# Convolution feed-forward: up-projection pairs by seven block products, gated product on GpSimd, joined VectorE operations

## The chip, the cores and the metric

The kernel runs on one core of one Trainium2 chip. The metric is the time of one execution on the device, in microseconds, as the median over several runs. The profile is one further execution, recorded by the hardware profiler. TensorE (PE) does the matrix products, VectorE (DVE) and GpSimd (POOL) elementwise work, ScalarE (ACT) activations and copies, and SyncE (SP) issues the transfers that bring weights from memory.

## The reference

Two transformer blocks of two layers each run one after the other on a sequence of 512 tokens with 1024 channels, in float32. The change touches the feed-forward part of the second block, which runs twice:

```python
def conv_ffn(h, w_up, conv_w, conv_b, w_down):      # h: 512 x 1024, w_up: 1024 x 5632, w_down: 2816 x 1024
    u = h @ w_up
    u = causal_depthwise_conv(u, conv_w, width=3) + conv_b
    a, gate = jnp.split(u, 2, axis=-1)
    return (jax.nn.silu(gate) * a) @ w_down
```

In front of it stands a root-mean-square norm over the channels with a gain, and its result is added to the residual x.

## The kernel before

Activations lie transposed in SBUF: 128 channels on the partitions, 512 tokens along them, so a tensor of 1024 channels is 8 tiles of 128 x 512. A weight tile ("ring tile") is 128 x 1024 float32 and gives 128 output channels: 8 blocks of 128 x 128, one for each input tile. Every product is made of three matmuls on rounded operands: each float32 number is split into a rounded part H (hi) and the remainder L (lo), and weight-hi x activation-H, weight-hi x activation-L and weight-lo x activation-H are summed in PSUM (`three`, lines 687 to 689). A tile is thus 24 matmuls of 512 columns.

The weight stream is a ring of four slots in SBUF (`raw`, `hi`, `lo`). SP loads a tile into a slot as soon as `lo_ready` says that the slot's former tile was split. `tick` on ScalarE (line 1547) rounds `raw` to `hi` (its activation is line 1557), and `tick` on VectorE (line 2170) subtracts to `lo` (line 2181). Each engine has its own instruction stream, written out in program order; semaphores couple them, and a wait holds up everything behind it on its engine.

The feed-forward works in three slabs of 8, 8 and 6 mid tiles (`SLABS`). A slab of n has n pairs of up tiles (tile a and tile gate of the same channels, alternating in the stream) and then 8 down tiles, which multiply the n mid tiles and are added to x. TensorE's part is `conv_ffn` at line 1209: `tiles_T(2 * n, yH, yL, ...)` and `tiles_T(8, midH, midL, ..., peel=True)`. The peeled form (`first_T`, lines 719 to 723) takes the first three tiles together, input tile by input tile, so that it can start before the last input is there.

For each up tile, VectorE (line 2817 onwards) multiplies the PSUM bank by the row factor of the norm (`st[:, s] = pb[:, s] * rows`, line 2839), then does its `tick`, then waits for ScalarE, which has scaled the result by the last tap and added the bias (line 1953), and adds the other two taps (lines 2855 and 2857). After a pair's taps ScalarE makes the silu of the gate tile (line 1938), VectorE multiplies the two tiles (line 2831), ScalarE rounds the product to `midH` (line 1956), and VectorE subtracts to `midL` (line 2848). GpSimd adds up the squares for the norms (`sum_all`, line 517) and is otherwise idle in this part.

The feed-forward of the first block already has the form that the change brings here, in `fast_group` (line 987). Two adjacent output tiles by 8 input tiles by 512 tokens are seen as a 2 x 2 by 2 x 2 block product (halves of the channels, halves of the tokens). It is made of seven products of half-size blocks instead of eight, each product 12 matmuls of 256 columns (line 1002). GpSimd forms the four needed sums of weight blocks (`weight_sums`, lines 556 to 562: three extra operands and one that replaces a block in the ring), and once a layer the sums of token blocks (`token_sums`, lines 536 to 543). ScalarE rounds the three extra operands (line 1684), VectorE subtracts (line 2433, and 2431 for the ring's own two tiles). TensorE makes four products, waits until ScalarE has copied out the first two partial sums, and then adds three products into the banks.

Of the kernel before, what the change touches and what calls it, by code (L numbers as in the profile page):

```python
# [7 lines left out]
F32 = mybir.dt.float32  # L8
# [3 lines left out]
ALU = mybir.AluOpType  # L12
# [18 lines left out]
FAST_SLABS, FAST_GROUPS = (1, 2, 3), 4  # L31

# [68 lines left out]
def build(nc, stream, first, xT, crow, pos, consts, decay, tables, ws, bs, vec2, wf, outT):  # L101
    with ExitStack() as ctx:
# [31 lines left out]
        scr = sb("scr", [P, 1280])  # L134
        cst = sb("cst", [P, C_ALL])
# [18 lines left out]
        zT = tab[:, 0:S]  # L154
        rows = tab[:, S:2 * S]
# [135 lines left out]
        fast_at = lambda l, j, g: (l * len(FAST_SLABS) + j - 1) * FAST_GROUPS + g  # L291
        gain2 = sb("gain2", [P, 8])
# [193 lines left out]
        def _(pool):  # L486
# [59 lines left out]
            def weight_sums(l, j, g):  # L546

                n, q = (l + 1) * LAYER_TILES - 64 + 16 * j + 2 * g, g % 2
                s0, s1 = 2 * q, 2 * q + 1
                a11, a12, a21, a22 = raw[:, s0, 0:S], raw[:, s0, S:2 * S], raw[:, s1, 0:S], raw[:, s1, S:2 * S]  # L550
                e2, e3, e4 = (act3[:, e_at(q, i)] for i in (2, 3, 4))
                pool.wait_ge(landed[s0], 16 * (n // RING + 1))
                pool.wait_ge(landed[s1], 16 * (n // RING + 1))
                if fast_at(l, j, g) >= 2:
                    pool.wait_ge(p_full, 5 * (fast_at(l, j, g) - 1))
# [7 lines left out]
                pool.drain().then_inc(w_sums, 1)  # L563

# [65 lines left out]
            sum_all(split=True)  # L630
            sum_all()
# [39 lines left out]
            sum_all(split=True)  # L671
            sum_last()
# [3 lines left out]
        def _(pe):  # L676
# [309 lines left out]

            def fast_group(l, j, g):

                at, q = fast_at(l, j, g), g % 2
                s0, s1, d0 = 2 * q, 2 * q + 1, 4 + 2 * q  # L990
                one_sum, other_sum = pb[:, s0, 0:256], pb[:, s1, 0:256]
                quarter = lambda k, t: (hH[:, KH[k], TH[t]], hL[:, KH[k], TH[t]])
                ring_part = lambda s, k: [w[:, s, k * S:(k + 1) * S] for w in (hi, lo)]
                extra = lambda i: (halved[:, eH_at(q, i)], halved[:, e_at(q, i)])

                def product(out, weights, tokens, first=True):

                    (wH, wL), (aH, aL) = weights, tokens
                    for k in range(4):
                        w = slice(k * P, (k + 1) * P)  # L1000
                        for n, (wP, aP) in enumerate(((wH, aH), (wH, aL), (wL, aH))):
                            ins = pe.matmul(out, wP[:, w], aP[:, k], start=first and k == n == 0, stop=k == 3 and n == 2,  # L1002
                                            skip_group_check=not first)
                    return ins

                pe.wait_ge(lo_ready, tiles.next())
                pe.wait_ge(bank_free, banks.next(2))
                product(one_sum, ring_part(s0, 0), quarter(0, 0)).then_inc(p_full, 1)
                pe.wait_ge(lo_ready, tiles.next())
                if j == 1 and g == 0:  # L1010
                    pe.wait_ge(t_lo, l + 1)
                product(other_sum, ring_part(s1, 0), (tokH[1], tokL[1])).then_inc(p_full, 1)
                if g >= 2:
                    pe.wait_ge(y_ready, y_k.value() + 2 * (g - 1))
                product(pb[:, d0, 0:256], ring_part(s0, 1), quarter(1, 0)).then_inc(tile_done, 1)
                product(pb[:, d0 + 1, 0:256], ring_part(s1, 1), (tokH[4], tokL[4])).then_inc(tile_done, 1)
                pe.wait_ge(e_lo, at + 1)
                pe.wait_ge(p_kept, 3 * at + 1)
                product(one_sum, extra(2), (tokH[2], tokL[2]), False).then_inc(p_full, 1)
                pe.wait_ge(p_kept, 3 * at + 2)  # L1020
                product(other_sum, extra(4), quarter(1, 1), False).then_inc(p_full, 1)
                pe.wait_ge(p_kept, 3 * at + 3)
                product(one_sum, extra(3), (tokH[3], tokL[3]), False).then_inc(p_full, 1)
# [185 lines left out]
            def conv_ffn(mean_at, last=False):  # L1209
                h0 = h_k.value()  # L1210
                h_k.next(8)
                for j, n in enumerate(SLABS):
                    if j == 0:
                        tiles_T(2 * n, yH, yL, (h_ready, h0), peel=True, between={mean_at: late_mean})
                    else:
                        tiles_T(2 * n, yH, yL, None)
# [171 lines left out]
            conv_ffn(4)  # L1388
# [145 lines left out]
            conv_ffn(5, last=True)  # L1534
# [5 lines left out]
        def _(act):  # L1540
# [386 lines left out]

            def conv_ffn(layer):

                wide_rows()  # L1930
                first = 0
                for j, n in enumerate(SLABS):

# [6 lines left out]
                    if j:  # L1940
                        tick(0)
                    for i in range(2 * n):
                        s, m = i % RING, i // 2
                        done.next()
                        if i + 1 < 2 * n:
                            tick((i + 1) % RING)
                        if i % 2 == 0 and m:
                            gate(m - 1)
                        ch = first + m + i % 2 * (FF2 // P)
# [4 lines left out]
                        if i % 2 == 0 and m:  # L1954
                            act.wait_ge(product, pr.next())
                            act.activation(midH[:, m - 1], A[:, 2 * (m - 1) % RING], ACT.Copy).then_inc(product_hi, 1)
# [189 lines left out]
        def _(dve):  # L2146
# [670 lines left out]
            def conv_ffn(layer):  # L2817
# [7 lines left out]
                for j, n in enumerate(SLABS):  # L2825
# [7 lines left out]
                    if j:  # L2833
                        tick(0)
# [416 lines left out]
```

## Time and profile before

| | us |
|---|---|
| median of 3 runs | 3203.16 |
| lowest and highest run | 3202.86, 3203.87 |
| span of the profiled execution, first to last instruction | 3201.8 |
| PE busy | 3186.1 |
| DVE busy | 1969.6 |
| ACT busy | 1271.3 |
| POOL busy | 404.6 |

The profiled execution's own time is known by its span; the runs lie 1.1 to 2.1 us above that span. The two feed-forwards with convolution start at 2194.02 and 2832.68 us of the span. Busy times are sums over the instructions of an engine, and a matmul's duration in the timeline (0.39 or 0.28 us) is longer than the distance to the next one, because matmuls are pipelined: what one costs is read from the distance between starts.

### The profile page before, as it was taken

What the parts mean: (1) busy time and instruction counts of PE and PEld (TensorE: products, weight loads), DVE (VectorE), ACT (ScalarE), POOL (GpSimd) and SP (SyncE); (2) the same over time, 40 slices, a digit from 0 to 9 for tenths busy, and PEclk for the clock granted to TensorE, in tenths of its full rate; (3) what the DMA queues carried; (4) which work ended last, traced back from release to release, by engine and by line L of the source; (5) the groups of instructions that cost most, each with busy time, mean ns of one, the idle gap of its engine ahead of it and who ended that gap; (6) DMA issues with size and microseconds to landing.
All of it is one profiled execution on the core that took longest, in us unless ns stands there. A gap on an engine that the chain in (4) does not pass through costs nothing.

```text
span 3201.8 us, 44978 instructions
## 1 busy us (share of the span) xinstructions
PE 3186.1 (100%) x16214; PEld 2672.4 (83%) x16214; DVE 1969.6 (62%) x2804; ACT 1271.3 (40%) x1734; POOL 404.6 (13%) x356
## 2 busy tenths in 40 slices
PE   9999999999999999999999999999999999999998
PEld 7788888889998788888889998768888888888887
DVE  8455567585557455557585555666665744585656
ACT  4433333334453433343334453254332523553423
POOL 2100000124221100000124221051000101320001
PEclk9999999999999999999999999999999999999999
DMA  7146324423323156324423322203222322122222
GB/s 267 67 167 206 126 94 167 140 92 106 106 99 106 55 169 208 121 98 166 142 87 106 106 99 83 86 21 112 99 99 93 105 99 92 47 85 100 92 99 79
DMA packets 100037, 359.24 MB, mean 112 GB/s; under 512 B 11056, under 2 KB 13360, under 8 KB 99760
## 3 DMA queue, kind: packets, MB, share of 16 engines
q1 hardware_dynamic: 98960, 354.08, 32.3%
q0 software_dynamic: 928, 3.17, 0.3%
q8 instruction: 94, 1.54, 0.2%
q14 instruction: 55, 0.45, 0.0%
HBM read 355.11 MB, written 2.10 MB: 112 GB/s over the span
## 4 chain that ended last, share of the span: by engine, by line
PE 94%; DVE 2%; POOLq 1%; issue 1%; ACT 1%; DVEq 1%; DMA 0%; ACTq 0%; SPq 0%; POOL 0%
PE pb L687 21%; PE pb L688 21%; PE pb L689 21%; PE pb L1002 6%; PE pb L719 2%; PE pb L720 2%; PE pb L723 2%; PE pb L759 2%; PE pb L757 2%; PE pb L758 2%; PE pb L1110 1%; PE pb L1485 1%; PE pb L1486 1%; PE pb L1487 1%; PE pb L978 1%
## 5 line engine op out<-in xcount | busy, mean ns | idle before, releaser
L1557 ACT ACTIVATE hi<-raw 128x1024 fp32r<-128x1024 f32 x500 | 524.8, 1056 | 850.0 <-PE pb L689 543.5
L2181 DVE TENSOR_TENSOR lo<-raw,hi 128x1024 fp32r<-128x1024 f32 (+1 forms) x500 | 617.6, 1241 | 330.1 <-ACT hi L1557 304.3
L687 PE MATMUL pb<-yH,hi 128*128 128x512 f32 (+1 forms) x1664 | 644.2, 387 | 0.0
L688 PE MATMUL pb<-yL,hi 128*128 128x512 f32 (+1 forms) x1664 | 644.0, 387 | 0.0
L689 PE MATMUL pb<-yH,lo 128*128 128x512 f32 (+1 forms) x1664 | 643.9, 387 | 0.0
L687 PE MATMUL pb<-hH,hi 128*128 128x512 f32 x1128 | 440.5, 391 | 0.0
L688 PE MATMUL pb<-hL,hi 128*128 128x512 f32 x1128 | 439.0, 389 | 0.0
L689 PE MATMUL pb<-hH,lo 128*128 128x512 f32 x1128 | 438.9, 389 | 0.0
L687 PEld LDWEIGHTS pb<-yH,hi 128*128 128x128 f32 x1664 | 312.5, 188 | 63.6
L689 PEld LDWEIGHTS pb<-yH,lo 128*128 128x128 f32 x1664 | 312.4, 188 | 63.5
L688 PEld LDWEIGHTS pb<-yL,hi 128*128 128x128 f32 x1664 | 312.5, 188 | 63.4
L689 PEld LDWEIGHTS pb<-hH,lo 128*128 128x128 f32 x1128 | 211.7, 188 | 44.2
L687 PEld LDWEIGHTS pb<-hH,hi 128*128 128x128 f32 x1128 | 211.8, 188 | 43.5
L688 PEld LDWEIGHTS pb<-hL,hi 128*128 128x128 f32 x1128 | 211.8, 188 | 43.2
L1570 ACT ACTIVATE st<-pb 128x512 f32<-128x512 f32 x128 | 76.7, 599 | 318.8 <-PE pb L689 312.6
L494 POOL TENSOR_TENSOR act<-act 128x512 f32<-128x512 f32 x15 | 27.3, 1822 | 995.2 <-ACT act L1624 995.2
L687 PE MATMUL pb<-halved,hi 128*128 128x512 f32 (+1 forms) x414 | 151.0, 365 | 0.0
L688 PE MATMUL pb<-halved,hi 128*128 128x512 f32 (+1 forms) x414 | 150.4, 363 | 0.0
L689 PE MATMUL pb<-halved,lo 128*128 128x512 f32 (+1 forms) x414 | 150.4, 363 | 0.0
L2160 DVE CUSTOM_DVE_ANT_0 raw<-raw,pb 128x1024 f32<-128x1024 f32 x96 | 112.3, 1219 | 33.3 <-ACT st L1570 21.0
L2839 DVE TENSOR_TENSOR st<-pb,tab 128x512 f32<-128x512 f32 x88 | 60.9, 692 | 76.2 <-PE pb L689 66.8
L757 PE MATMUL pb<-hi,hH 128*128 128x512 f32 x256 | 99.8, 390 | 0.0
(486 smaller groups left out, 5237.5 us busy)
## 6 DMA issues: line engine op xcount, KB each, us to landing
raw<-stream SPq DMA_DIRECT2D x648, 512.0 KB, 3.3
yF<-first SPq DMA_DIRECT2D x8, 512.0 KB, 12.0
act<-first SPq DMA_DIRECT2D x8, 512.0 KB, 16.5
x<-xT SPq DMA_DIRECT2D x4, 512.0 KB, 7.6
outT<-act SPq DMA_DIRECT2D x7, 256.0 KB, 2.2
act<-crow POOLq DMA_DIRECT2D x2, 512.0 KB, 5.6
tab<-decay SPq DMA_DIRECT2D x1, 1024.0 KB, 7.8
scr<-ws POOLq DMA_DIRECT2D x2, 256.0 KB, 3.1
```

Of the source, the lines that this page charges most:

```text
L687: pe.matmul(out, whi, ahi, start=first, stop=False)
L688: pe.matmul(out, whi, alo, start=False, stop=False)
L689: return pe.matmul(out, wlo, ahi, start=False, stop=last)
L719: pe.matmul(pb[:, s], hi[:, s, w], aH[:, k], start=k == 0, stop=False)
L720: pe.matmul(pb[:, s], lo[:, s, w], aH[:, k], start=False, stop=False)
L723: ins = pe.matmul(pb[:, s], hi[:, s, w], aL[:, k], start=False, stop=k == ks - 1)
L757: pe.matmul(pb[:, t], aH[:, k, a], hi[:, s, w], start=k == 0, stop=False)
L1002: ins = pe.matmul(out, wP[:, w], aP[:, k], start=first and k == n == 0, stop=k == 3 and n == 2, skip_group_check=not first)
L1557: act.activation(hi[:, s], raw[:, s], ACT.Copy).then_inc(hi_ready, 1)
L1570: act.activation(st[:, s:s + 1], pb[:, b:b + 1], func, bias=bias, scale=scale).then_inc(bank_free, 1)
L2160: dve.tensor_tensor_reduce(w, w, c_all, 1.0, 0.0, ALU.mult, ALU.add, m).then_inc(lo_ready, 1)
L2181: dve.tensor_tensor(lo[:, s, 0:width], raw[:, s, 0:width], hi[:, s, 0:width].bitcast(F32), ALU.subtract).then_inc(lo_ready, 1)
```

## The change

Of the up pairs, the last 4 of the first slab and all 8 and 6 of the others (`CONV_FAST`) go by the seven-product form. `seven_products` is the former `fast_group` with its banks, operands and waits as arguments, and `conv_group` calls it. Around it:

- GpSimd gets `conv_pairs`. It makes the token sums once a layer (`conv_tokens`), then for each pair the four weight sums (`four_sums`, the body of the former `weight_sums`), and the gated product and its remainder of the pair before the last.
- ScalarE rounds the two ring tiles and the three extra operands of the next pair (`conv_hi`), copies four partial results of the current one, and does the gate and the rounding of the pair before.
- VectorE makes both ring remainders of a pair in one operation of 2048 elements (`conv_lo`), the remainder of the three extra operands (`conv_sum_lo`), two additions out of PSUM, one multiply by the row factor over both tiles, and the taps of both.
- The two table slices `zT` and `rows` change places, a scratch of six tiles (`ext`) is new, and the scratch for GpSimd's DMA descriptors is set to 4096.

```diff
+CONV_FAST = (4, 8, 6)
...
-        zT = tab[:, 0:S]
-        rows = tab[:, S:2 * S]
+        zT = tab[:, S:2 * S]
+        rows = tab[:, 0:S]
...
+            def four_sums(at, n, sums):
...
                 pool.wait_ge(landed[s0], 16 * (n // RING + 1))
                 pool.wait_ge(landed[s1], 16 * (n // RING + 1))
+                if at >= 2:
+                    pool.wait_ge(p_full, 5 * (at - 1))
                 pool.tensor_tensor(e3, a11, a21, ALU.subtract)
                 pool.drain()
                 pool.tensor_tensor(a21, a21, a22, ALU.add)
...
+            def conv_tokens(layer):
+
+                for k in range(4):
+                    a, b = ext[:, 2 * (k % 2)], ext[:, 2 * (k % 2) + 1]
+                    t1, t2, t3, t4 = (c_raw_token(i)[:, k] for i in (1, 2, 3, 4))
+                    pool.tensor_scalar(a, x[:, k], v2[:, W_FFN + 8 * layer + k:W_FFN + 8 * layer + k + 1], None, ALU.mult)
+                    pool.tensor_scalar(b, x[:, k + 4], v2[:, W_FFN + 8 * layer + k + 4:W_FFN + 8 * layer + k + 5], None,
+                                       ALU.mult)
+                    pool.drain()
+                    pool.tensor_tensor(t1, a[:, TH[1]], a[:, TH[0]], ALU.subtract)
+                    pool.tensor_tensor(t3, b[:, TH[1]], a[:, TH[1]], ALU.subtract)
+                    pool.drain()
+                    pool.tensor_tensor(t2, b[:, TH[1]], t1, ALU.subtract)
+                    pool.drain()
+                    pool.tensor_tensor(t4, b[:, TH[0]], t2, ALU.subtract)
+                    pool.drain()
+                pool.sem_inc(t_sums, 1)
...
+                    def product_of(m):
+
+                        pool.wait_ge(gated, layer * sum(SLABS) + sum(SLABS[:j]) + m + 1)
+                        p = A[:, 2 * m % RING]
+                        pool.tensor_tensor(p, p, A[:, 2 * m % RING + 1], ALU.mult)
+                        pool.drain().then_inc(product, 1)
+                        pool.wait_ge(product_hi, layer * (sum(SLABS) - 3) + sum(SLABS[:j]) - j + m + 1)
+                        pool.tensor_tensor(midL[:, m], p, midH[:, m].bitcast(F32), ALU.subtract)
+                        pool.drain().then_inc(y_ready, 1)
+
+                    sums_of(first)
+                    for m in range(first, n):
+                        if m + 1 < n:
+                            sums_of(m + 1)
+                        if m:
+                            product_of(m - 1)
...
+                    for m in range(n - CONV_FAST[j], n):
+                        conv_group(layer, j, m)
...
+                    for m in range(plain, n):
+                        q = m % 2
+                        s0, s1 = 2 * q, 2 * q + 1
+                        keep(m, 0, c_kept(q, 0), 4 + 2 * q)
+                        if m + 1 < n:
+                            conv_hi(layer, j, m + 1, 0)
...
+                        keep(m, 1, st[:, s1, TH[1]], s1)
+                        if m + 1 < n:
+                            conv_hi(layer, j, m + 1, 1)
...
+                        if m:
+                            gate(m - 1)
+                        act.wait_ge(tile_done, done.next(2))
+                        act.activation(st[:, s1, TH[0]], pb[:, 5 + 2 * q, TH[0]], ACT.Copy).then_inc(p_kept, 1)
+                        keep(m, 2, c_kept(q, 1), 4 + 2 * q)
+                        if m + 1 < n:
+                            conv_hi(layer, j, m + 1, 2)
...
+                        if m:
+                            product_rounded(m - 1)
+                        if m >= 2:
+                            act.wait_ge(y_ready, c_mid(layer, j, m - 1))
+                        step(m, 0)
+                        step(m, 1)
...
+            def conv_lo(layer, j, m):
...
+                dve.wait_ge(hi_ready, split.next(2))
+                dve.wait_ge(w_sums, at + 1)
+                dve.tensor_tensor(lo[:, s], raw[:, s], hi[:, s].bitcast(F32), ALU.subtract).then_inc(lo_ready, 2)
+
+            def conv_sum_lo(layer, j, m):
+
+                dve.wait_ge(e_hi, c_at(layer, j, m) + 1)
+                dve.tensor_tensor(c_sumL(m % 2), c_sum(m % 2), c_sumH(m % 2).bitcast(F32), ALU.subtract).then_inc(e_lo, 1)
...
+                    for m in range(plain, n):
+                        at, q = c_at(layer, j, m), m % 2
+                        s0, s1 = 2 * q, 2 * q + 1
+                        if m + 1 < n:
+                            conv_lo(layer, j, m + 1)
...
+                        dve.wait_ge(p_kept, c_kept_at(at) + 4)
+                        dve.wait_ge(tile_done, done.next(2))
+                        dve.wait_ge(p_full, 5 * at + 4)
+                        u = st[:, s0]
+                        dve.tensor_tensor(u.rearrange("p (t s) -> p t s", t=2), pb[:, s0:s1 + 1, 0:256],
+                                          scr[:, q * S:(q + 1) * S].rearrange("p (t s) -> p t s", t=2), ALU.add)
+                        if m + 1 < n:
+                            conv_sum_lo(layer, j, m + 1)
...
+                        dve.wait_ge(p_full, 5 * at + 5)
+                        xs, u = pb[:, 4 + 2 * q, 0:256], st[:, s1]
+                        xx = bass.AP(xs.tensor, xs.offset, [xs.ap[0], (0, 2), (1, 256)])
+                        both = u.rearrange("p (t s) -> p t s", t=2)
+                        dve.tensor_tensor(both, xx, both, ALU.add).then_inc(bank_free, 2)
+                        dve.drain()
+                        u = st[:, s0:s1 + 1]
+                        dve.tensor_tensor(u, u, rows.rearrange("p (a s) -> p a s", a=1).to_broadcast([P, 2, S]), ALU.mult)
+                        dve.drain().then_inc(u_ready, 2)
+                        drained.next(2)
+                        taps(m, 0)
+                        taps(m, 1)
...
-    nc = bacc.Bacc("TRN2", target_bir_lowering=False, num_devices=1)
+    nc = bacc.Bacc("TRN2", target_bir_lowering=False, num_devices=1, dynamic_dma_scratch_size=4096)
```

In the first slab of a layer ScalarE waits for the token sums at its fifth plain tile (`i == RING`), rounds them, and rounds the first group's weights at the sixth and seventh. VectorE makes the token remainders at the sixth, the ring remainders of the first group at the seventh and those of its extra operands at the eighth.

## Rows read from the trace of the kernel before

**Rows 1.** The page: busy time by engine, the granted clock in 40 slices, one transfer row.

```profile
PE 3186.1 (100%) x16214; PEld 2672.4 (83%) x16214; DVE 1969.6 (62%) x2804; ACT 1271.3 (40%) x1734; POOL 404.6 (13%) x356
...
PEclk9999999999999999999999999999999999999999
...
raw<-stream SPq DMA_DIRECT2D x648, 512.0 KB, 3.3
```

**Rows 2.** Timeline of PE, up tiles: start, duration, line, operands, count, idle before.

```profile
2221.72 0.39 PE L687 MATMUL pb<-yH,hi 128*128 128x512 f32 x1
...
2232.60 0.39 PE L687 MATMUL pb<-yH,hi 128*128 128x512 f32 x1
```

**Rows 3.** Timeline of PE, first matmuls of two neighbouring seven-product groups.

```profile
728.47 0.28 PE L1002 MATMUL pb<-hH,hi 128*128 128x256 f32 x1
...
738.54 0.28 PE L1002 MATMUL pb<-hH,hi 128*128 128x256 f32 x1
```

**Rows 4.** Timeline of DVE over one up pair in the convolution.

```profile
2227.11 0.69 DVE L2839 TENSOR_TENSOR st<-pb,tab 128x512 f32<-128x512 f32 x1
2227.94 1.23 DVE L2181 TENSOR_TENSOR lo<-raw,hi 128x1024 fp32r<-128x1024 f32 x1
2229.08 0.69 DVE L2831 TENSOR_TENSOR act<-act 128x512 f32<-128x512 f32 x1
2229.89 0.75 DVE L2855 SCALAR_TENSOR_TENSOR act<-st,v,act 128x511 f32<-128x511 f32 x1
...
2236.02 0.69 DVE L2839 TENSOR_TENSOR st<-pb,tab 128x512 f32<-128x512 f32 x1
```

**Rows 5.** Timeline of ACT beside it.

```profile
2224.13 1.05 ACT L1557 ACTIVATE hi<-raw 128x1024 fp32r<-128x1024 f32 x1
2227.05 0.63 ACT L1938 ACTIVATE act<-act 128x512 f32<-128x512 f32 x1 [1.88 <-DVEq L2858]
2227.88 0.82 ACT L1953 ACTIVATE act<-st,v 128x512 f32<-128x512 f32 x1 [0.20 <-DVEq L2840]
```

**Rows 6.** Line 2433 alone: count, least, median and greatest ns.

```profile
L2433 DVE TENSOR_TENSOR halved<-act,halved x24: 1751/1752/2845, 729.6 to 1884.9; 128x1536 fp32r<-128x1536 f32 x24
```

**Rows 7.** Timeline of DVE, 726 to 732 us.

```profile
726.18 3.46 DVE L2431 TENSOR_TENSOR lo<-raw,hi 128x1024 fp32r<-128x1024 f32 x2 [4.54 <-POOLq L563]
729.56 2.84 DVE L2433 TENSOR_TENSOR halved<-act,halved 128x1536 fp32r<-128x1536 f32 x1
```

**Rows 8.** Timeline of POOL, 726 to 734 us.

```profile
726.26 2.30 POOL L556 TENSOR_TENSOR act<-raw 128x512 f32<-128x512 f32 x1 [0.24 <-issue]
728.70 2.09 POOL L558 TENSOR_TENSOR raw<-raw 128x512 f32<-128x512 f32 x1
730.96 2.60 POOL L560 TENSOR_TENSOR act<-raw 128x512 f32<-128x512 f32 x1 [0.18 <-issue]
```

**Rows 9.** Timeline of DVE, two places where POOL works too.

```profile
720.24 1.41 DVE L2447 SCALAR_TENSOR_TENSOR x<-pb,mod,x 128x512 f32<-128x512 f32 x2
...
2174.40 1.78 DVE L2290 SCALAR_TENSOR_TENSOR yL<-x,v,yH 128x512 fp32r<-128x512 f32 x1
```

**Rows 10.** Timeline of POOL at the same two places.

```profile
720.40 1.29 POOL L556 TENSOR_TENSOR act<-raw 128x512 f32<-128x512 f32 x1 [16.45 <-DVE halved L2420]
...
2174.24 1.39 POOL L522 TENSOR_TENSOR act<-act 128x512 f32<-128x512 f32 x1 [0.85 <-ACT act L1611]
```

**Rows 11.** Lines 643 and 498 alone, on POOL: least, median and greatest ns.

```profile
L643 POOL TENSOR_SCALAR st<-tab,cst x20: 594/602/1976, 2688.4 to 2738.2; 128x128 f32<-128x128 f32 x16, 128x256 f32<-128x256 f32 x4
L643 POOL TENSOR_SCALAR scr<-tab,cst x4: 916/920/924, 2691.5 to 2736.8; 128x256 f32<-128x256 f32 x4
...
L498 POOL TENSOR_TENSOR act<-act x9: 739/741/1718, 630.3 to 1601.5; 128x256 f32<-128x256 f32 x9
```

**Rows 12.** Timeline of POOL, last work before the first convolution's up tiles.

```profile
2198.45 1.44 POOL L529 TENSOR_TENSOR halved<-act,halved 128x512 fp32r<-128x512 f32 x1 [0.80 <-ACT halved L1751]
```

**Rows 13.** One stretch: length, busy PE, PEld, DVE, ACT, POOL, clock, DMA.

```profile
3180.00:3201.00 21.00, 13.46 (x103) 12.50 (x101) 11.33 (x26) 4.29 (x10) 3.24 (x4) 0.89 0.30 100
```

More of the change, by code:

```diff
@@ L134, in build @@
         scr = sb("scr", [P, 1280])
+        with nc.sbuf_tensor("extR", [P, 6, S], F32R) as extR:
+            pass
+        ext = sb("ext", [P, 6, S])
         cst = sb("cst", [P, C_ALL])
@@ L630, in _ @@
             sum_all(split=True)
+            conv_pairs(0)
             sum_all()
@@ L671, in _ @@
             sum_all(split=True)
+            conv_pairs(1)
             sum_last()
@@ L985, in first_tiles_halved, with product_of @@
                 tile_T(3, hH, hL)
+            ring_part = lambda s, k: [w[:, s, k * S:(k + 1) * S] for w in (hi, lo)]
+            def product_of(out, weights, tokens, first=True):
+                (wH, wL), (aH, aL) = weights, tokens
+                for k in range(4):
+                    w = slice(k * P, (k + 1) * P)
+                    for n, (wP, aP) in enumerate(((wH, aH), (wH, aL), (wL, aH))):
+                        ins = pe.matmul(out, wP[:, w], aP[:, k], start=first and k == n == 0, stop=k == 3 and n == 2,
+                                        skip_group_check=not first)
+                return ins
@@ L987, in fast_group @@
             def fast_group(l, j, g):
                 at, q = fast_at(l, j, g), g % 2
[L990 to L1021, printed above, removed]
@@ L1206, in _, with conv_ffn @@
                 y_k.next(8)
-            def conv_ffn(mean_at, last=False):
+            def conv_ffn(layer, mean_at, last=False):
                 h0 = h_k.value()
@@ L1533, in _ @@
                 ins.then_inc(tile_done, 1)
-            conv_ffn(5, last=True)
+            conv_ffn(1, 5, last=True)
             final_mean(1)
@@ L1938, in gate, with step @@
                         act.activation(A[:, s], A[:, s], ACT.Silu).then_inc(gated, 1)
[L1940 to L1949, printed above, removed]
+                    def step(m, i):
+                        s = 2 * m % RING + i
+                        ch = first + m + i * (FF2 // P)
                         w, b = (v2[:, a + layer * k * UP + ch:a + layer * k * UP + ch + 1] for a, k in (
@@ L1957, in conv_ffn @@
                     gate(n - 1)
-                    first += n
                     if j < len(SLABS) - 1:
-                        tiles_T(8, lambda i, s: None, uses_st=False)
+                        for k in range(KT):
+                            if k < 5:
+                                tick(k % RING)
+                            elif k == 6:
+                                for part in range(3):
+                                    conv_hi(layer, j + 1, 0, part)
+                            act.wait_ge(tile_done, done.next())
```

198 lines of the change are left out of this document (160 added, 38 removed).

## The prediction

> **What bounds the kernel now.** I read the page first: TensorE is busy for all of the span at an unthrottled clock, VectorE for 62%, GpSimd for 13% [rows 1]. So the time is TensorE's instruction stream, and an edit pays only if it shortens that stream and nothing else falls behind it. Next the timeline of TensorE inside the convolution block: the tile that starts at 2221.72 is followed two tiles later by the one at 2232.60 [rows 2]. A pair of up tiles costs 10.88 us for 48 matmuls, no gaps. The first transformer's slabs already use the seven-product form: one group starts at 728.47, the next at 738.54, so 84 matmuls of 256 columns cost 10.07 us [rows 3]. 18 pairs a layer (4, 8 and 6 of the slabs) and two layers make 36 pairs, and TensorE alone would win 36 x 0.81 = 29 us.
>
> Then I read what the other engines must do in 10.07 us. The timeline of VectorE over a pair in which it was catching up shows its own pace: the multiply by the row factor starts at 2227.11 and the same one of the next pair at 2236.02, so 8.91 us without a wait [rows 4]. That is 2 us under the pair's 10.88.
>
> **VectorE after the change, by itself.** Pitches from [rows 4]: an instruction with a drain behind it takes 0.83 (row factor, each tap), one without it its duration less about 0.08 (2227.94 plus 1.23, next at 2229.08). Of a pair after the change:
> - both remainders in one operation of 2048 elements. 1024 take 1.23 [rows 4], 1536 take 1.75 [rows 6], so 2048 extrapolate to 2.28, pitch 2.20. Two separate ones were 2.28: this edit wins 0.1.
> - the remainder of the three weight sums, 1536 elements: pitch 1.67, new.
> - two additions out of PSUM, 0.61 and (with the drain) 0.83, new; 512 elements out of PSUM take 0.69 [rows 4].
> - the row factor over both tiles, 1024 elements, 1.22. Its cover goes: before, a remainder of 1.23 stood between the row factor and the first tap and hid ScalarE's scaling, which starts 0.08 after its input and takes 0.82 [rows 5]. Now nothing stands there, so VectorE waits 0.95 until the first tap: 2.17 in all.
> - four taps, 4 x 0.83 = 3.34.
> - the gated product and its remainder (0.81 + 0.80) go to GpSimd.
>
> Sum 2.20 + 1.67 + 0.61 + 0.83 + 2.17 + 3.34 = 10.82 us. That is already over the 10.07 of the products and no better than the 10.88 of today. Bounds: 10.0 if the wait for ScalarE could be filled, 11.3 if nothing overlaps.
>
> **GpSimd beside it.** It gets six two-input operations of 512 elements a pair: four weight sums, the product, its remainder. One alone takes 1.29 (at 720.40, where VectorE reads PSUM [rows 9, 10]). But they don't run beside VectorE. At 726 us both want to work: VectorE's two remainders take 3.46, where two of 1.23 overlapped by 0.08 would take 2.38, and the next takes 2.84 for 1.75 [rows 6, 7], and GpSimd's three take 2.30, 2.09 and 2.60 for 1.3 [rows 8]. The starts and ends interlock: GpSimd ends at 728.56, VectorE at 729.64, GpSimd at 730.79, VectorE at 732.40, GpSimd at 733.56. That is strict alternation: 730.79 - 729.64 = 1.15 us for an operation of GpSimd, 729.64 - 728.56 = 1.08 for a remainder of 1.22 (0.14 of its startup lies under the other), and 2.84 - 1.75 = 1.09 lost to VectorE each time. A tap-like operation with two SBUF inputs does it too: 1.78 at 2174.40 against 0.75, under a GpSimd addition of 1.39. One that reads PSUM and one SBUF tensor doesn't: 1.41 for two at 720.24, with GpSimd at its 1.29 [rows 9, 10].
>
> So I price the pair by that shared resource. VectorE's seven operations with two SBUF inputs hold it for 2.28 + 1.75 + 1.22 + 3.00 = 8.25, less 0.14 of startup each = 7.3; GpSimd's six for 6 x 1.15 = 6.9: 14.2 us. Laid out in order from the addition that closes pair m, it comes out the same. Row factor to 2.05; first weight sum runs in the wait for ScalarE, to 3.20; tap, sum, tap, sum, tap, sum, tap alternate to 9.1; the remainders to 11.5; GpSimd's product to 12.65 while VectorE adds out of PSUM; remainder of the sums to 14.25; GpSimd's last waits and ends at 15.4, where the next round has just begun. **T = 14.2 us a pair.** Lower end 10.8 (every GpSimd operation falls into a gap of VectorE), upper end 10.8 + 6 x 1.09 = 17.4 (none does). I take 14.2, since it needs no luck: a saturated resource and a chain that agree.
>
> The Trainium skill (SBUF — State Buffer, "Who interferes with whom") says that a VectorE instruction with two SBUF inputs contends with a GpSimd instruction that reads SBUF, and that whichever issues first holds the shared pair for the whole instruction. By that rule the pair is rival (c) below; the trace agrees on who collides, and with 1.15 for 1.29 shows a slightly smaller price.
>
> **ScalarE** gains four small copies and the rounding of the sums a pair, and stays under 9 of 14 us. Its order matters once: in pair m the last copies stand behind the gate of pair m-1, which waits for the taps, so the seventh product waits too. With taps at 9.1, gate 0.63 [rows 5] and two copies, it can start at about 10.8 and ends at 12.3, before VectorE needs it at 14.2: hidden. SP's transfers into the ring are issued as both remainders finish, as before, two at a time; a load then has a round of over 10 us, and the page's median from issue to landing is 3.3 [rows 1]. The smaller DMA scratch and the exchange of two table slices cost nothing I can see in the rows; at most GpSimd's few own DMAs wait by a microsecond.
>
> **Per slab** of n such pairs. Rounds n - 2 are full (14.2 against 10.88, +3.3). The last has no weight sums and has ring remainders instead: 10.8 - 3.87 + 3.42 = 10.4, and with the product's two operations in the way about 12.0, +1.1. The first group's latency replaces a pair's, about 0. Slabs: n = 4: 7.7; n = 8: 20.9; n = 6: 14.3. Together 42.9 a layer. The first three down tiles take one mid tile every 2.04 us (nine matmuls of 0.227, [rows 2]), and the last mid tile is ready some 9 us after its closing addition against 10 to 14: hidden.
>
> **Token sums, once a layer.** GpSimd starts them when it has finished the norm's sum at 2199.9 [rows 12]. Per k: two scalings of 512 elements (0.60 for 128 and 0.92 for 256 [rows 11], so 1.56), four 256-wide operations at 0.74, drains: 6.7, in all 27 us if alone, to 2227. From 2210.6 VectorE works too, and the alternation stretches it by some 10, to 2236. At its fifth tile ScalarE waits for them in order; then four token roundings (4.2), gate, scaling, VectorE's taps, four token remainders (4.6), taps, row factor, remainders of the group: 18.4 uncontended, 19.5 taken. The first group starts at 2255.5 instead of 2238.04 (three tiles of 5.44 after 2221.72 in [rows 2]): 17.5 lost, and 2.4 for VectorE's backlog: 19.9 a layer. Bounds 5 and 30.
>
> **Sum.** 2 x (42.9 + 19.9) = +125.6 us on the profiled span of 3201.8, so 3327.4. The median of the runs, 3203.2, lies 1.4 above the span: forecast **3329 us**.
>
> **Rivals.**
> (a) *No collision in steady state*: GpSimd's operations fall into VectorE's gaps. T = 10.82, pairs about even, token sums 2 x 10: 3223. For it: 2.9 us of gaps a pair. Against: 6.9 us must fit there.
> (b) *Faster, TensorE stays the bound*: VectorE keeps 10.07, which needs both no collision and a filled wait for ScalarE; it decides at VectorE's round crossing 10.07. Gain 29 less small token losses: 3179. Against: 10.82 already without GpSimd.
> (c) *Blocking at full length*: nothing of a startup overlaps, so T = 8.25 + 6 x 1.29 = 16.0; 12 full rounds a layer cost 1.8 more each: 3329 + 2 x 12 x 1.8 = 3372. For it: gaps may be missed. Against: the interlocked starts above.
> (d) *TensorE's clock falls*. It would be busy 10.07 of 14.2, 71%. At 13.46 of 21 us the granted clock was 0.89 [rows 13]. Held at its lower level (1.2 of 2.4 GHz) a group takes 20.1, over VectorE's round: 3329 + 2 x 12 x 5.9 = 3471. Against: 0.89 is near the upper level, and a part of a slower TensorE hides under VectorE's 14.2. The Trainium skill (TensorE: Matmul & The Clock Gate, "The HAM clock gate") says that the chip's default is the throttled clock and that activity releases it; by that rule this rival happens if the idle parts are long enough.
>
> **Chances.** Forecast 68% (own range 3280 to 3360), (a) 12%, (b) 4%, (c) 12%, (d) 4%. Range for 8 in 10: 3230 to 3390. A change under 0.2% (6 us) can't be told from none. Faster 5% ((b) and a sliver of (a)), same 4%, slower 91%.
>
> **What would show it.** In the new profile: starts of neighbouring groups 14.2 apart in the slab of eight (10.9: (a); 10.07: (b)); VectorE's share near full in these slabs with taps of 1.8 instead of 0.75; GpSimd's sums near 2 us instead of 1.3; TensorE idle some 4 us a pair, released by a remainder on VectorE; a hole of about 17 us before the first group of each layer, ending on the token chain. I am wrong if GpSimd's 512-wide operations stay at 1.3 with VectorE's at their old durations.

## The result, and the profile after

The changed kernel takes 3338.9 us (median of 4 runs, 3337.4 to 3339.2), the kernel before 3203.3 in runs on the same chip: ratio 1.042, 95% interval 1.041 to 1.044. It is slower by 135.6 us; the profiled execution has a span of 3337.5 against 3201.8, a difference of 135.7. The forecast was 3329, the range 3230 to 3390.

The page of the changed kernel, busy time by engine and TensorE's granted clock in 40 slices, to be read against [rows 1]:

```profile
PE 3206.5 (96%) x17510; PEld 2747.1 (82%) x17510; DVE 2141.7 (64%) x2784; ACT 1367.2 (41%) x1922; POOL 841.8 (25%) x612
...
PEclk9999999999999999999999999999999999989999
```

TensorE had no idle time before and now has 4%. VectorE's share went up by only two points, though it is the new bound: its share is a mean over the whole span, and the pairs that changed are about a sixth of it. The timeline of VectorE over two rounds in the first slab of eight shows the bound. Columns are start, duration, engine, line, operation and operands, count, and the idle time before with what ended it. It answers to [rows 4] (before, VectorE's own pace was 8.91 us a pair):

```profile
2422.32 1.54 DVE L3072 TENSOR_TENSOR st<-st,tab 128x1024 f32<-128x1024 f32 x1
...
2436.60 1.53 DVE L3072 TENSOR_TENSOR st<-st,tab 128x1024 f32<-128x1024 f32 x1
2439.11 0.75 DVE L3014 SCALAR_TENSOR_TENSOR act<-st,v,act 128x511 f32<-128x511 f32 x1 [0.97 <-ACT act L2051]
2439.93 1.63 DVE L3016 SCALAR_TENSOR_TENSOR act<-st,v,act 128x510 f32<-128x510 f32 x1
2441.64 1.63 DVE L3014 SCALAR_TENSOR_TENSOR act<-st,v,act 128x511 f32<-128x511 f32 x1
2443.34 1.60 DVE L3016 SCALAR_TENSOR_TENSOR act<-st,v,act 128x510 f32<-128x510 f32 x1
2445.16 2.29 DVE L2984 TENSOR_TENSOR lo<-raw,hi 128x2048 fp32r<-128x2048 f32 x1 [0.21 <-issue]
2447.37 0.68 DVE L3059 TENSOR_TENSOR st<-pb,scr 128x512 f32<-128x512 f32 x1
2447.97 2.24 DVE L2989 TENSOR_TENSOR halved<-act,tabR 128x1536 fp32r<-128x1536 f32 x1
2450.13 0.68 DVE L3069 TENSOR_TENSOR st<-pb,st 128x512 f32<-128x512 f32 x1
2450.90 1.54 DVE L3072 TENSOR_TENSOR st<-st,tab 128x1024 f32<-128x1024 f32 x1
```

From one row factor to the next are 14.28 and 14.30 us, with no wait in them but the 0.97 for ScalarE's scaling and 0.21 of issue. The same engine's round was 10.82 by itself in the prediction, and the difference stands in the durations: three taps take 1.62 instead of 0.75 (+0.87 each), the remainder of the sums 2.24 instead of 1.75 (+0.49), the row factor 1.54 instead of 1.23 (+0.31). 10.82 + 2.61 + 0.49 + 0.31 = 14.23. The two additions that read PSUM kept their 0.68. GpSimd in the same stretch, which answers to [rows 8, 10]:

```profile
2439.44 1.57 POOL L581 TENSOR_TENSOR raw<-raw 128x512 f32<-128x512 f32 x1
2441.20 1.53 POOL L583 TENSOR_TENSOR act<-raw 128x512 f32<-128x512 f32 x1 [0.18 <-issue]
2442.87 1.53 POOL L585 TENSOR_TENSOR act<-raw,act 128x512 f32<-128x512 f32 x1
2445.72 2.88 POOL L621 TENSOR_TENSOR act<-act 128x512 f32<-128x512 f32 x1 [1.31 <-ACT act L2042]
2449.39 1.98 POOL L624 TENSOR_TENSOR halved<-act,halved 128x512 fp32r<-128x512 f32 x1 [0.79 <-ACT halved L2056]
```

Ends lie between ends again: a sum ends at 2441.01, a tap at 2441.56, a sum at 2442.73, a tap at 2443.27, a sum at 2444.40, a tap at 2444.94. The product starts beside the joint remainder (2445.16 to 2447.45), waits for it, and ends 1.15 after it, at 2448.60. That 1.15 is the number from which the prediction priced the pair.

The page of waits names what TensorE waited for (total, times, longest):

```profile
PE pb L1066 <- ACT scr L2061: 65.8, 33, 2.9
PE pb L1066 <- DVE lo L2984: 34.4, 2, 19.1
PE pb L790 <- DVE st L3069: 13.1, 6, 2.2
```

The first row is the seventh product once in each of the 24 full rounds, for 1.6 to 2.9 us, waiting for ScalarE's last copy, which stands behind the gate, and nine shorter waits of 0.3 to 0.8. The second is the two holes before the first group of each layer. The third stands at the end of each slab. Together they are 113 us of idle TensorE. The rest is busy time: TensorE is busy for 20 us more than before, though its products are 29 us less work, so part of them ran slower: the mean granted clock of the span fell from 0.999 to 0.983. The clock by window (length, busy PE, PEld, DVE, ACT, POOL, granted clock, DMA share, GB/s):

```profile
2403.00:2418.00 15.00, 13.39 (x87) 13.19 (x88) 13.50 (x10) 7.46 (x12) 12.16 (x7) 0.79 0.20 70
2418.00:2432.00 14.00, 10.26 (x85) 9.88 (x83) 12.50 (x10) 6.84 (x12) 11.16 (x7) 1.00 0.21 76
...
2464.00:2468.00 4.00, 4.00 (x12) 3.10 (x12) 2.81 (x5) 1.52 (x2) 0.00 (x0) 0.60 0.28 109
```

At a granted clock of 1.00 TensorE was idle for 3.7 us of 14, at 0.79 for 1.6 us of 15. The row factors there lie 14.67, 14.33 and 14.28 us apart, so at most 0.4 us of the slower matmuls reached the time inside the slab.

**Where the 136 us are.** The distance between the first matmuls of two stages, before and after (for the slab of eight, before 2325.08 to 2412.12; after, 2353.63 to 2459.47):

| stage of a layer | first layer | second layer | predicted |
|---|---|---|---|
| start of the convolution to the first group | +15.4 | +19.2 | +17.5 |
| pairs of the slabs of 4, 8, 6 | +7.8, +18.8, +11.6 | +8.0, +18.4, +11.6 | +7.7, +20.9, +14.3, and 2.4 of backlog |
| first three down tiles of the three slabs | +12.0 | +12.0 | 0 |
| sum | 65.8 | 69.3 | 62.8 |

With 0.7 ahead of the first convolution that is 135.8; the other stages kept their lengths within 0.1. The second layer is counted from its first matmul, at 2830.42 us before and 2896.78 after; the 2832.68 given above is that of its second input tile.

### The profile page after: what moved, and what is told of

The parts are those of the page before. It is cut to its first block, busy times and chain, and to the rows that moved or that the text cites. A ratio compares the mean times of both kernels' runs of the same rounds, so it can differ in the third digit from the quotient of the medians.

```text
span 3337.5 us, 48048 instructions
## 1 busy us (share of the span) xinstructions
PE 3206.5 (96%) x17510; PEld 2747.1 (82%) x17510; DVE 2141.7 (64%) x2784; ACT 1367.2 (41%) x1922; POOL 841.8 (25%) x612
## 4 chain that ended last, share of the span: by engine, by line
PE 78%; DVE 9%; issue 3%; POOLq 3%; DVEq 2%; ACT 2%; DMA 1%; POOL 1%; SPq 0%; ACTq 0%
PE pb L758 16%; PE pb L760 16%; PE pb L759 16%; PE pb L1066 9%; DVE act L3016 2%; DVE act L3014 2%; PE pb L790 2%; PE pb L794 2%; PE pb L828 2%; PE pb L830 2%; PE pb L829 2%; PE pb L791 2%; DVEq L3070 2%; DVE st L3072 1%; PE pb L1200 1%
## 5 line engine op out<-in xcount | busy, mean ns | idle before, releaser
L2340 DVE TENSOR_TENSOR lo<-raw,hi 128x1024 fp32r<-128x1024 f32 (+1 forms) x428 | 540.1, 1270 | 292.4 <-ACT hi L1647 268.5
L758 PE MATMUL pb<-yH,hi 128*128 128x512 f32 (+1 forms) x1088 | 420.2, 386 | 0.0
L759 PE MATMUL pb<-yL,hi 128*128 128x512 f32 (+1 forms) x1088 | 420.0, 386 | 0.0
L760 PE MATMUL pb<-yH,lo 128*128 128x512 f32 (+1 forms) x1088 | 419.9, 386 | 0.0
L759 PEld LDWEIGHTS pb<-yL,hi 128*128 128x128 f32 x1088 | 204.5, 188 | 41.0
L760 PEld LDWEIGHTS pb<-yH,lo 128*128 128x128 f32 x1088 | 204.4, 188 | 41.1
L758 PEld LDWEIGHTS pb<-yH,hi 128*128 128x128 f32 x1088 | 204.4, 188 | 41.0
L1066 PE MATMUL pb<-hH,hi 128*128 128x256 f32 x576 | 164.7, 286 | 0.0
L1066 PE MATMUL pb<-hL,hi 128*128 128x256 f32 x576 | 164.2, 285 | 0.0
L1066 PE MATMUL pb<-hH,lo 128*128 128x256 f32 x576 | 164.1, 285 | 0.0
```

Of the source, the lines that this page charges most:

```text
L758: pe.matmul(out, whi, ahi, start=first, stop=False)
L759: pe.matmul(out, whi, alo, start=False, stop=False)
L760: return pe.matmul(out, wlo, ahi, start=False, stop=last)
L2340: dve.tensor_tensor(lo[:, s, 0:width], raw[:, s, 0:width], hi[:, s, 0:width].bitcast(F32), ALU.subtract).then_inc(lo_ready, 1)
```

## The experiments

Each changes the new kernel or the one before. GpSimd's four weight sums, its gated product and that product's remainder are "the six operations". A run with fills leaves the filled sums or products out, so its output is not the right one and only its time is used. Ratios are to the kernel before, with 95% intervals; the two runs with a part of the six as fills and the one with the token sums as fills rest on two executions each.

**Without the reads of GpSimd's six operations.** All six fill the same outputs.

```
-                 pool.tensor_tensor(e3, a11, a21, ALU.subtract)
+                 pool.memset(e3, 0.0)
...
-                        pool.tensor_tensor(p, p, A[:, 2 * m % RING + 1], ALU.mult)
+                        pool.memset(p, 0.0)
```

> The changed kernel, with GpSimd's six operations a pair (four weight sums, gated product, its remainder) replaced by fills of the same outputs: it writes as much and reads nothing, so these results are not computed. Order, waits and all other engines' work are as changed. Theory (the shared read port of VectorE and GpSimd sets the round of 14.3 us): collisions go, taps take 0.75 instead of 1.63, the round falls to VectorE's own 10.8; 12 full rounds a layer x 3.5 and three last ones x 1.8 make 2 x 47 = 95 us, so about 3244. Rival A (the chain gate, ScalarE's copy, seventh product sets the round, whatever the port): the round stays 14.3, 3339. Rival B (VectorE falls below TensorE's 10.07): 3220 or less.

Measured: 3234.6, ratio 1.010 (1.008 to 1.011). VectorE's timeline in this kernel:

```profile
2374.02 1.22 DVE L3082 TENSOR_TENSOR st<-st,tab 128x1024 f32<-128x1024 f32 x1
2376.21 0.75 DVE L3024 SCALAR_TENSOR_TENSOR act<-st,v,act 128x511 f32<-128x511 f32 x1 [0.97 <-ACT act L2061]
...
2382.82 1.75 DVE L2999 TENSOR_TENSOR extR<-ext,extR 128x1536 fp32r<-128x1536 f32 x1
...
2385.26 1.23 DVE L3082 TENSOR_TENSOR st<-st,tab 128x1024 f32<-128x1024 f32 x1
...
2396.15 1.23 DVE L3082 TENSOR_TENSOR st<-st,tab 128x1024 f32<-128x1024 f32 x1
```

Every duration is back at its own, and the round is 10.9 us (five of the slab's seven took 10.84 to 10.90, one 11.24, the last 10.32). So 104 of the 136 us come with GpSimd's six reading operations. A fill is also shorter than they are (0.53 us against 1.29), so this run alone doesn't tell their reads from their length; the eighteen fills further down do. The step "VectorE by itself 10.82" is confirmed too: without a collision the pair is just as long as before the change, and the seven products win nothing.

**Only the product's two, and only the four sums, as fills.**

> The changed kernel with only the gated product and its remainder on GpSimd replaced by fills (not computed); the weight sums stay. Theory: their price on VectorE is 0.31 on the row factor and 0.49 on the remainder of the sums, 0.8 of 14.3, and more where the sums then fall under operations that read PSUM: round 12.5 to 13.6, 3320 to 3296. Rival (a count of the port's holders alone, 7.3 + 4 x 1.15 = 11.9): 3281. Rival A (the chain through ScalarE): 3339.

> The changed kernel with only the four weight sums on GpSimd replaced by fills (not computed); gated product and its remainder stay. Theory: three taps lose 0.88 each less, round about 11.6, 3339 - 24 x 2.7 = 3274. Rival A (the chain through ScalarE): 3339.

Measured: 3291.4 (1.027, 1.025 to 1.029) with the product's two as fills, rounds of 12.95 and a last one of 10.33; 3270.6 (1.021, 1.019 to 1.023) with the four sums as fills, rounds of 11.7 and a last one of 12.23. The second came within 4 us of its 3274; the first came out 4.6 below the range that the theory gave it, between that and the count by the port alone. From 14.3, two operations bring 1.35 and four bring 2.6: 0.65 to 0.68 us each, well under the 1.15 for which one holds the shared resource. The sum of the holders is a price only while they fill the round: with four of the six left it gives 11.9, and the round is 12.95, since the resource then stands idle where the order of the operations leaves gaps. The last round, which has no sums, is short or long by the product alone.

**The same load put on the kernel before.** Idle operations on a scratch of their own, after each gate:

```
+                for m in range(sum(SLABS) - 1):
+                    pool.wait_ge(gated, layer * sum(SLABS) + m + 1)
+                    for _ in range(6):
+                        pool.tensor_tensor(spare[:, 2], spare[:, 0], spare[:, 1], ALU.add)
+                        pool.drain()
```

Six additions; six fills; eighteen fills (`range(18)`); six multiplies by a constant, which read one tensor (`pool.tensor_scalar(spare[:, 2], spare[:, 0], 0.5, None, ALU.mult)`).

> The kernel before, with one thing added: after each gate in the convolution blocks GpSimd does six additions of 512 elements on a scratch of its own that nobody else reads or waits for (21 pairs a layer). Result and all dependencies of the others are as before. Theory (port): a pair's eight two-input operations of VectorE hold the port for 5.7 us and GpSimd's six for 6.9, 12.6 against TensorE's 10.88, so the kernel gets slower by waiting for VectorE: some 1.7 a pair less what the slabs' ends hide, +25 to +60 us, about 3248. Rival (GpSimd's operations find gaps in VectorE's stream, or the loss in the changed kernel comes from its longer chains): 3203 within 3.

> The same with six fills of 512 elements in the place of the six additions: GpSimd writes SBUF and reads nothing. Theory (only GpSimd's reads collide): VectorE's durations stay, 3203 within 3. Rival (any work of GpSimd on SBUF collides): VectorE's taps get longer than 0.75 and the time grows, 3210 or more.

> The kernel before, with 18 idle fills of 512 elements on GpSimd after each gate, on a scratch of its own: 18 x 0.53 = 9.5 us of GpSimd's time a pair, as much as six additions stretched by collisions would take. It controls the fills of six, which kept GpSimd busy for only 3.2 us a pair. Theory (reading operations contend, GpSimd's mere activity doesn't): 3203, within 3, and VectorE's durations unchanged. Rival (any long activity of GpSimd does it): VectorE's taps and remainders stretched, and a time near the 3310 of the six additions.

> The kernel before, with six idle operations of 512 elements on GpSimd after each gate that read one SBUF tensor (a multiply by a constant) instead of two. Theory A (what counts is that GpSimd's operation reads SBUF): VectorE's taps and remainders are stretched as by the additions of two inputs, and since one takes some 1.5 us instead of 1.3, the time is as long as theirs or longer: 3300 to 3335. Theory B (only operations with two inputs on both sides contend): no collision, 3203, within 3.

Measured: additions 3310.4, ratio 1.033 (1.032 to 1.035); six fills 3204.6, 1.0004 (0.9995 to 1.0014); eighteen fills 3204.8, 1.0005 (0.9995 to 1.0014); one input 3204.8, 1.0004 (0.9994 to 1.0013). The groups of instructions from 2230 to 2530 (count, busy us, mean ns), with the additions:

```profile
L552 POOL TENSOR_TENSOR spare<-spare 128x512 f32<-128x512 f32 x99 | 165.8, 1674 | 136.4 <-ACT act L1951 124.2 <-issue 0.9
L2868 DVE SCALAR_TENSOR_TENSOR act<-st,v,act 128x511 f32<-128x511 f32 x33 | 40.5, 1227 | 3.4
L2844 DVE TENSOR_TENSOR act<-act 128x512 f32<-128x512 f32 x16 | 26.2, 1635 | 1.5 <-ACT act L1951 1.5
L2852 DVE TENSOR_TENSOR st<-pb,tab 128x512 f32<-128x512 f32 x33 | 22.8, 691 | 15.2 <-PE pb L702 12.1 <-issue 0.5
```

with eighteen fills:

```profile
L552 POOL MEMSET spare<- 128x512 f32 x359 | 189.6, 528 | 111.2 <-ACT act L1951 67.7 <-issue 2.5
L2868 DVE SCALAR_TENSOR_TENSOR act<-st,v,act 128x511 f32<-128x511 f32 x40 | 30.0, 751 | 4.3
L2844 DVE TENSOR_TENSOR act<-act 128x512 f32<-128x512 f32 x21 | 14.4, 686 | 2.2 <-ACT act L1951 2.2
```

and with one input:

```profile
L552 POOL TENSOR_SCALAR spare<-spare 128x512 f32<-128x512 f32 x122 | 205.9, 1688 | 95.0 <-ACT act L1951 76.1 <-issue 18.9
L2868 DVE SCALAR_TENSOR_TENSOR act<-st,v,act 128x511 f32<-128x511 f32 x40 | 30.8, 769 | 4.3
L2870 DVE SCALAR_TENSOR_TENSOR act<-st,v,act 128x510 f32<-128x510 f32 x40 | 35.7, 891 | 3.2
L2844 DVE TENSOR_TENSOR act<-act 128x512 f32<-128x512 f32 x21 | 22.5, 1073 | 2.2 <-ACT act L1951 2.2
```

Six additions that nobody waits for cost the old kernel 107 us: VectorE's multiply goes from 0.69 to 1.64, its taps from 0.75 to 1.2 in the mean, and a pair of up tiles from 10.88 to 13.9 where VectorE is backlogged. So the collision alone is a sufficient cause; the new form of the product isn't needed for it. My 25 to 60 us was too little: I let most of it vanish in the 2 us of slack of a pair. The eighteen fills keep GpSimd as busy (189.6 us of 300) and change nothing, so it isn't that GpSimd runs, but that it reads.

The operation with one input met neither expectation: the time is that of no collision, but VectorE's durations are not. Its multiply grows by 0.39, the subtraction for `midL` by 0.23 (0.69 to 0.92), one of the two taps by 0.14, the other hardly: VectorE is busy for 213.0 of the 300 us instead of 192.7, 0.17 us for each operation of GpSimd, where an addition costs it 0.75 (the excess of five groups over their own durations, 74 us, by 99). That fits in the slack, so the time doesn't show it. GpSimd's operation itself is stretched, from 1.49 at the least to 2.50 us at the most, so part of the collision is paid there. The Trainium skill (SBUF — State Buffer, "Who interferes with whom") has a VectorE instruction with two SBUF inputs contend with any GpSimd instruction that reads SBUF, and says of VectorE's 2-port modes that whoever issues first holds the shared pair for the whole instruction. For a GpSimd operation with two inputs the runs agree on who collides, and it holds 1.15 of its 1.29 us; for one with one input they show a much smaller price for VectorE, and the measurement decides. How it comes about is not settled.

**Token sums as fills.** The sums of token blocks are filled instead of computed.

```
-                    pool.tensor_tensor(t1, a[:, TH[1]], a[:, TH[0]], ALU.subtract)
...
+                    for t in (t1, t2, t3, t4):
+                        pool.memset(t, 0.0)
```

> The changed kernel with the token sums of each layer replaced by fills of the same outputs (not computed). The two holes before the first group of a layer are 15.3 and 19.1 us. Theory (the holes end on the token chain, which GpSimd's 32 us of sums start): VectorE reaches its fifth tile at 2227 instead of 2231 and the chain behind it takes some 16 us: holes of about 5 each, 3339 - 24 = 3315. Rival (the hole is VectorE's own pile-up behind the fifth tile: token remainders, joint remainders): holes stay over 11, 3330 or more.

Measured: 3322.6, ratio 1.037 (1.035 to 1.039), between the two. The holes shrank from 15.28 and 19.08 to 9.45 and 8.53, not to 5. The changed kernel's TensorE at the two holes, then ScalarE and VectorE in the first:

```profile
2254.19 0.58 PE L1066 MATMUL pb<-yH,hi 128*128 128x256 f32 x1 [15.28 <-DVE lo L2984]
...
2960.26 0.58 PE L1066 MATMUL pb<-yH,hi 128*128 128x256 f32 x1 [19.08 <-DVE lo L2984]
...
2232.07 3.90 ACT L2071 ACTIVATE hH<-hF 128x1024 fp32r<-128x1024 f32 x4 [4.61 <-POOLq L603]
...
2242.72 5.77 DVE L3032 TENSOR_TENSOR hL<-hF,hH 128x1024 fp32r<-128x1024 f32 x4
...
2251.84 2.29 DVE L2984 TENSOR_TENSOR lo<-raw,hi 128x2048 fp32r<-128x2048 f32 x1 [0.24 <-issue]
```

With the fills ScalarE no longer waits 4.61 for GpSimd, but GpSimd's weight sums for the first group now come when VectorE works on plain tiles. VectorE and GpSimd there, in the kernel with the fills:

```profile
2222.86 1.58 DVE L3006 SCALAR_TENSOR_TENSOR act<-st,v,act 128x511 f32<-128x511 f32 x1
2224.53 1.61 DVE L3008 SCALAR_TENSOR_TENSOR act<-st,v,act 128x510 f32<-128x510 f32 x1
...
2222.34 1.56 POOL L581 TENSOR_TENSOR raw<-raw 128x512 f32<-128x512 f32 x1
```

So a collision that had been in the hole moved in front of it, and what is left is the chain of roundings, gate, taps, token remainders and joint remainder. I had put more than half of the hole on GpSimd's token sums; the runs put 5.8 us of 15.3 and 10.6 of 19.1 on them.

**The product and its remainder back on VectorE.**

```
+                        if m:
+                            multiplied(m - 1)
+                            dve.drain().then_inc(product, 1)
```

> The changed kernel with one part undone: gated product and its remainder of every pair are on VectorE again (between the ring remainders and the closing addition), GpSimd keeps the weight sums. The full computation. Theory (VectorE's own time plus what collides): VectorE's own round grows from 10.8 to 12.4, four weight sums are left to collide, two or three of them with taps: 14.2 to 15.1, 3337 to 3360. Rival (a count of the port's holders, 8.4 + 4.6 = 13.0): 3308. Rival (GpSimd's queue of six operations sets the round): 12.4, 3294.

Measured: 3350.8, ratio 1.046 (1.045 to 1.048), inside the theory's range. GpSimd is freed of two operations, but VectorE takes on two of 0.7 to 1.8 us, and the rounds of the slab of eight are uneven, 12.8 to 16.2, with a last one of 12.15. Both rivals (3308 and 3294) fall. Moving them to GpSimd was right, and worth 12 us.

**The two joint operations taken apart.** The row factor tile by tile (`for u in (st[:, s0], st[:, s1])`), and a pair's ring remainders as two operations (`for s in (2 * q, 2 * q + 1)`).

> The changed kernel with one part undone: the row factor is one operation for each tile again, so ScalarE's scaling of the first tile runs under the second operation. The full computation. By VectorE's own stream this saves the wait of 0.95 less one operation's start, 0.5 us a pair, 18 us in all: 3321 (the rival: a serial sum decides). Theory (the port is full, and the wait is where one weight sum ran for nothing): the round stays within 0.2 of 14.3, 3334 to 3344.

> The changed kernel with one edit undone: a pair's ring remainders are two VectorE operations of 1024 elements instead of one of 2048. Theory (what counts is the time for which the shared resource is held): two operations cost 2 x 1.22 against 2.29 and each gives back 0.14 of startup, so the sum moves by about 0.0 to 0.15 us a pair, times 30 pairs: 3339 to 3343. Rival (the joint operation matters because GpSimd can't get in between): separated, GpSimd's operation slips in between and the remainder is late by 1.1 us on each of 24 full rounds: 3365.

Measured: row factor apart 3340.7, ratio 1.043 (1.041 to 1.045). The time is the theory's, the round isn't quite: 14.6, where it had 14.3 within 0.2, and a last one of 11.7 instead of 12.25. The second row factor covers ScalarE, but the first tap, 0.75 in the changed kernel, now collides too and takes 1.59. Remainders apart 3349.0, ratio 1.046 (1.044 to 1.047): 10.1 us more than joined, rounds of 14.58 instead of 14.30, and a first one of 14.6 instead of 13.4 in the slabs of eight and six; the holes are 1.1 shorter. That is 0.3 us in most rounds, above the 0.0 to 0.15 of the theory and far from the rival's 1.1. The joint remainder helps, by more than its shorter own time.

**Fills, and the row factor apart.**

> The changed kernel with GpSimd's six operations a pair replaced by fills of the same outputs (sums, product and its remainder are not computed), and in addition the row factor as two operations of 512 elements, one a tile. The same without the second edit took 3234.6, with a round of 10.84. Theory: with GpSimd out of the way VectorE's own chain is the bound, and in it the wait for ScalarE behind the joint row factor is bare; apart, the second row factor covers it, the first tap comes 1.73 instead of 2.17 us after the start, the round is 10.4, and 30 pairs give back 0.44 each: 3221. Rival (the round of 10.84 is not VectorE's chain but TensorE's wait for ScalarE's copies): no change, 3234.

Measured: 3218.4, ratio 1.005 (1.003 to 1.006), rounds of 10.37. The wait behind the joint row factor was worth 16 us here, where GpSimd is out of the way, and nothing where it isn't. And even with GpSimd's reads gone and that wait covered, the kernel doesn't beat the one before: two holes of 11.5 and 15.3 us and VectorE's 10.37 eat the 0.8 us a pair that TensorE gives.

## Why the prediction was right, and where it missed

- *VectorE alone 10.82, no better than today*: right. 10.84 to 10.90 with GpSimd's reads gone.
- *The shared resource, 14.2 us a pair*: right. 14.3 measured (13.4 in the first round of the slabs of eight and six), and where the resource is full the terms are those of the sum: a GpSimd operation ends 1.15 after VectorE's, PSUM readers untouched, fills without effect. The chain laid out in order holds too, within 0.3 us at each step: counted from the closing addition at 2435.83, the fourth tap was to end at 9.1 and ended at 9.11, the ring remainders at 11.5 and 11.62, the product at 12.65 and 12.77, the remainder of the sums at 14.25 and 14.38. With four operations instead of six the sum alone is 1.05 short. Rival (a) (10.8) and rival (b) (10.07) fall with the first round. Rival (c), 16.0 at full blocking, falls too.
- *A last round of 12.0*: 12.23 to 12.25. Rounds together: 43.8 us a layer more than before (7 rounds of the slab of eight 97.5 against 76.2, and 8.2 and 14.2 in the others), against 42.9.
- *First group and end of a slab "about 0", down tiles "hidden"*: mis-sized, the largest miss. Each slab's first three down tiles took 4.6, 4.5 and 2.9 us longer, 24 us in all; 11 of that come back, since the down tiles start earlier behind the last row factor than I had them. Net 6.5 us a layer against my 2.4 of backlog. I asked when the last mid tile is ready, and it was in time; the wait is for a bank. TensorE and VectorE at the end of the slab of eight:

```profile
2459.47 0.40 PE L790 MATMUL pb<-halved,hi 128*128 128x512 f32 x1
...
2463.20 0.47 PE L790 MATMUL pb<-halved,hi 128*128 128x512 f32 x1 [2.19 <-DVE st L3069]
...
2464.95 0.63 PE L790 MATMUL pb<-halved,hi 128*128 128x512 f32 x1
...
2460.15 0.68 DVE L3059 TENSOR_TENSOR st<-pb,scr 128x512 f32<-128x512 f32 x1
2460.75 1.70 DVE L2340 TENSOR_TENSOR lo<-raw,hi 128x1024 fp32r<-128x1024 f32 x1
2462.38 0.68 DVE L3069 TENSOR_TENSOR st<-pb,st 128x512 f32<-128x512 f32 x1
```

  The third down tile's bank is freed by VectorE's last addition of the group at 2463.06, behind a ring remainder that a GpSimd operation stretched (1.70 instead of 1.23). Not all of the wait is GpSimd's: with the six operations as fills it is still there six times, at 1.0 us instead of 2.2:

```profile
PE pb L800 <- DVE st L3079: 6.2, 6, 1.0
```

  The pause then costs a second time: the next matmuls start 0.43 apart instead of 0.23, at the granted clock of 0.60 shown above.
- *The hole, 17.5*: 15.4 and 19.2 by layer, a mean of 17.3. Its parts were off: GpSimd's token sums took 31.2 us in the first layer, not 36 (the collisions stretched them by 4.4 us, not 10; why by less stays open), and ScalarE waited 4.6 for them. The second layer's sums start 2.6 us later behind the norm and end 4.1 later, and its hole is 3.8 longer.
- *The seventh product starts at 10.8 of the round, hidden*: it does wait for ScalarE, 2.5 us a round, and is hidden under VectorE's 14.3 as said. TensorE's idle time per round was to be 4 us and to end on a remainder of VectorE; it is 2.5 in most, and what ends it is ScalarE's copy.
- *Rival (d), the clock falls*: happened in part. The granted clock was 0.79 to 1.00 in these rounds, with at most 0.4 us of one round lost inside the slab, since the slower stretches lie under VectorE's round. At a slab's end nothing covers them.

The errors add up to 10 us: 8 from the slab's ends, 2 from the rounds, none from the holes' sum.

## What to carry to other kernels

Before work is moved from VectorE or to an idle GpSimd, add up both engines' operations that read two SBUF tensors as one resource, and lay them out in order as well: the sum is the round only where the order leaves the resource no idle time (14.2 for 14.3 with six operations, 11.9 for 12.95 with four). A trace with a single collision gives the price (here 1.15 us for 512 elements, with the loser's whole wait visible in its duration). A cheaper matrix product is worth nothing when the second engine's round is already as long as the old one: price the round of each engine before that of the contended pair. At a stage's end, ask of each bank who frees it and what stands ahead of that instruction, not only when the operands are ready.

## What the hardware showed that I had not expected

- A GpSimd operation with one SBUF input collides with VectorE, but costs VectorE 0.17 us in the mean instead of 0.75; a fill doesn't at all, at 0.53 us each.
- With about 2.5 us of idle TensorE in rounds of 14, neighbouring stretches show a granted clock of 0.79 and of 1.00. Behind the pause of 2.2 us at a slab's end matmuls run at the lower of the two levels, 1.2 GHz, 0.43 us apart, and then at 2.4 GHz, 0.23 apart.
- The joint remainder of 2048 elements takes 2.29 us, as extrapolated from 1024 and 1536, but joining saves 0.3 us a pair where GpSimd contends.
